# Output projection in 512-column products over paired weight chunks, and products without a reader in TensorE's waits before the experts

### What does this kernel compute?

```python
mix = jnp.concatenate([na_out, sw_out], axis=-1) @ w_out[l]      # (1024 x 1024) @ (1024 x 1024)
x = x + gate_a * rmsnorm(mix, g_post_mix[l])
h = rmsnorm(x, g_pre_ffn[l]) * (1.0 + scale_f) + shift_f
y = hierarchical_moe(h, ...)    # router logits (36 columns), top group, top-2 experts, then
                                # silu(t @ w_gate[e]) * (t @ w_up[e]) @ w_down[e], weighted
x = x + gate_f * rmsnorm(y, g_post_ffn[l])
```

### What was edited?

The four chunks of W_out are ordered 0, 2, 3, 1 in DRAM, and their buffers are renamed so that chunks 0 and 3 (columns 0 to 511 of the output) stand at one regular distance, and chunks 1 and 2 at another. All halves but the very first one take two chunks in one product of 512 columns. The first half keeps 256-column products, since its chunks arrive one by one. `keep_warm` issues f32 products of the identity with 512 columns of constants into a PSUM bank that nobody reads: 5, 1 and 4 around the last logits, 7 after the starts, 6 before the expert count is loaded.

```diff
--- before.py
+++ after.py
@@ -151,10 +151,12 @@
         grow = [sbt(f"grow{i}", [P, D], F32, 122 + 4 * i) for i in range(2)]
         gfin = sbt("gfin", [P, D], F32, 202)
 
-        WO = (138, 170, 154, 178)
+        WO = (138, 170, 178, 154)
         wof = [sbt(f"wof{i}", [P, K, CH], F32, WO[i]) for i in range(4)]
-        wol = [sbt(f"wol{i}", [P, K, CH], F32R, WO[i]) for i in range(4)]
-        woh = [sbt(f"woh{i}", [P, K, CH], F32R, (146, 10, 18, 162)[i]) for i in range(4)]
+        woh_far, wol_far = (sbt(n, [P, 2, 2 * K * CH], F32R, at) for n, at in (("woh_far", 146), ("wol_far", 138)))
+        woh_near, wol_near = (sbt(n, [P, 2, K * CH], F32R, at) for n, at in (("woh_near", 10), ("wol_near", 170)))
+        woh, wol = ([(far if c in (0, 3) else near)[:, c // 2, 0:K * CH].rearrange("p (k n) -> p k n", k=K) for c in range(4)]
+                    for far, near in ((woh_far, woh_near), (wol_far, wol_near)))
         ob = [sbt(f"ob{i}", [P, K, P], F32, 130 + 4 * i) for i in range(2)]
         mh = [sbt(f"mh{i}", [P, K, P], F32R, 90 + 4 * i) for i in range(2)]
         ml = [sbt(f"ml{i}", [P, K, P], F32R, 98 + 4 * i) for i in range(2)]
@@ -585,6 +587,11 @@
                     weigh(s - 1)
             weigh(STEPS - 1)
 
+            def keep_warm(bank, n):
+
+                for _ in range(n):
+                    pe.matmul(ps[:, bank, :], ident, kt[:, 0:512], start=True, stop=True)
+
             def h2_transposes(t):
                 pe.wait_ge(h2_ok, t + 1)
                 for k in range(K):
@@ -610,17 +617,27 @@
                     mm = pe.matmul(ps[:, 7, g:g + 1], red[t % 2][:, g, :], ones[:, 0:1], start=True, stop=True)
                 mm.then_inc(osum_mm, 1)
 
+            def mix_first():
+                for c in range(4):
+                    pe.wait_ge(wout_hi, c + 1)
+                    if c < 3:
+                        pe.wait_ge(wout_lo, K * (c + 1))
+                    else:
+                        pe.wait_ge(wlast_lo, 1)
+                    bank, half = ((0, 0), (1, 0), (1, 1), (0, 1))[c]
+                    dst = ps[:, bank, CH * half:CH * half + CH]
+                    for k in range(4):
+                        mm = three(dst, mh[0][:, k, :], ml[0][:, k, :], woh[c][:, k, :], wol[c][:, k, :], k == 0, k == 3)
+                return mm
+
             def mix_half(t, g):
-                for c in range(4):
-                    if t == 0 and g == 0:
-                        pe.wait_ge(wout_hi, c + 1)
-                        if c < 3:
-                            pe.wait_ge(wout_lo, K * (c + 1))
-                        else:
-                            pe.wait_ge(wlast_lo, 1)
-                    dst = ps[:, 2 * g + c // 2, CH * (c % 2):CH * (c % 2) + CH]
+                if t == 0 and g == 0:
+                    return mix_first()
+                for i, (hi, lo) in enumerate(((woh_far, wol_far), (woh_near, wol_near))):
+                    dst = ps[:, 2 * g + i, :].rearrange("p (c n) -> p c n", c=2)
                     for k in range(4 * g, 4 * g + 4):
-                        mm = three(dst, mh[t % 2][:, k, :], ml[t % 2][:, k, :], woh[c][:, k, :], wol[c][:, k, :], k == 4 * g, k == 4 * g + 3)
+                        cols = slice(CH * k, CH * k + CH)
+                        mm = three(dst, mh[t % 2][:, k, :], ml[t % 2][:, k, :], hi[:, :, cols], lo[:, :, cols], k == 4 * g, k == 4 * g + 3)
                 return mm
 
             for t in range(T):
@@ -642,9 +659,13 @@
                     logits(t - 2)
                 if t >= 1:
                     h2_transposes(t - 1)
+            pe.wait_ge(o_root, T)
+            keep_warm(7, 5)
             logits(T - 2)
             h2_transposes(T - 1)
+            keep_warm(7, 1)
             logits(T - 1)
+            keep_warm(7, 4)
 
 
             pe.wait_ge(r_pre, 1)
@@ -656,6 +677,8 @@
             pe.matmul(ps[:, 6, 32:32 + NE + LANES], rw[0:NE + 1, R_NBW:R_NBW + P], kt[0:NE + 1, C_BEFORE:C_BEFORE + NE + LANES], start=True, stop=True)
             pe.matmul(ps[0:NE, 6, 1:2], kt[0:NE, C_UPTO:C_UPTO + NE], rw[0:NE, R_NBW:R_NBW + 1], start=True, stop=True)
             pe.matmul(ps[0:NE, 6, 2:3], kt[0:NE, C_DOWN:C_DOWN + NE], rw[0:NE, R_NBW:R_NBW + 1], start=True, stop=True).then_inc(start_mm, 1)
+            pe.wait_ge(na_out, T)
+            keep_warm(0, 7)
 
             for i in range(16):
                 if i % 8 == 0:
@@ -667,6 +690,7 @@
             pe.matmul(ps[:, 4, 0:2 * MAXB], ones[0:NE, :], rw[0:NE, R_HIT:R_HIT + 2 * MAXB], start=True, stop=True).then_inc(next_mm, 1)
 
 
+            keep_warm(0, 6)
             pe.wait_ge(np_ok, 1)
             n_pairs = pe.value_load(btab[0:1, 0:1], min_val=NE // LANES - 2, max_val=MAXB // 2 - 2) + 2
 
@@ -1663,7 +1687,7 @@
         "w_mix_ada": a["w_ada"][0, :, :2 * D].reshape(K, P, 4, 512).transpose(2, 1, 0, 3),
         "w_ada": a["w_ada"][0, :, 2 * D:].reshape(2, 4, P, 8, 512).transpose(3, 0, 2, 1, 4).reshape(N_ADA, P, 4, 512),
         "w_in": chunks(a["w_in"][0], np.array([8, 6, 7, 4, 5, 0, 1, 2, 3])),
-        "w_out": chunks(a["w_out"][0], np.arange(4)),
+        "w_out": chunks(a["w_out"][0], np.array([0, 2, 3, 1])),
         "w_router": wr.reshape(K, P, 36).transpose(1, 0, 2),
         "w_gu": gu.reshape(NE, K, P, 2 * FF).transpose(0, 2, 1, 3),
         "w_down": a["w_down"][0].reshape(NE, 2, P, D).transpose(0, 2, 1, 3),
```

### Where does the old version spend its time?

The page is one execution under the profiler, slowest core; times in us unless marked ns, Lnnn a source line. Parts: engine busy times, 40 slices in busy tenths (PEclk is TensorE's granted clock), DMA queues, the critical chain, the costliest instruction groups (busy, mean ns, idle before and its releaser), DMA issues. The chain is left out here.

```text
span 947.5 us, 14738 instructions
## 1 busy us (share of the span) xinstructions
PE 836.0 (88%) x5354; PEld 565.3 (60%) x5354; DVE 459.9 (49%) x1121; ACT 328.6 (35%) x725; POOL 193.7 (20%) x293
## 2 busy tenths in 40 slices
PE   0799998999999999998899973699999899998944
PEld 0699998987766666668899963233333333332311
DVE  4784766451148887875867668011111111111128
ACT  0872011422048889885354430011111011111123
POOL 0000000000001101332100010245555355553200
PEclk9999998999999999998999975799999899998978
DMA  8901247842003333501122176299999999999767
GB/s 356 391 12 46 90 168 282 300 140 67 1 32 116 97 117 92 187 26 45 48 87 86 49 302 274 84 403 326 368 401 390 425 347 349 349 396 398 287 267 302
DMA packets 39736, 201.49 MB, mean 213 GB/s; under 512 B 10113, under 2 KB 10241, under 8 KB 26753
## 3 DMA queue, kind: packets, MB, share of 16 engines
q0 software_dynamic: 20736, 120.62, 32.8%
q1 hardware_dynamic: 18946, 80.15, 23.4%
HBM read 233.24 MB, written 23.07 MB: 271 GB/s over the span
## 5 line engine op out<-in xcount | busy, mean ns | idle before, releaser
L691 PE MATMUL ps<-wgu,xgT 128*64 128x512 f32 x768 | 177.7, 617 | 12.2 <-DMA wgu<-in_w_gu,ixg 10.2
L691 PEld LDWEIGHTS ps<-wgu,xgT 128*64 128x64 f32 x768 | 57.4, 142 | 128.7 <-issue 127.3
L401 PE MATMUL ps<-wh,hh 128*128 128x256 f32 x320 | 92.7, 290 | 4.6 <-ACT vraw L812 4.5
L402 PE MATMUL ps<-wh,hl 128*128 128x256 f32 x320 | 91.6, 286 | 0.0
L403 PE MATMUL ps<-wl,hh 128*128 128x256 f32 x320 | 91.5, 286 | 0.0
L1416 DVE COPY hidT<-ps 128x256 f32<-128x256 f32 x24 | 10.2, 424 | 164.4 <-PE ps L698 164.4
L711 PE MATMUL ps<-wd,hidT 128*64 128x512 f32 x384 | 87.7, 598 | 1.7 <-DVE hidT L1416 1.7
L401 PE MATMUL ps<-woh,mh 128*128 128x256 f32 x256 | 75.0, 293 | 4.1 <-ACT x L903 2.5
L1469 POOL COPY pb<-nsink 128x1 f32<-128x1 f32 x64 | 10.5, 199 | 332.7 <-PE ps L403 274.0
L403 PE MATMUL ps<-wol,mh 128*128 128x256 f32 x256 | 73.7, 288 | 0.0
L402 PE MATMUL ps<-woh,ml 128*128 128x256 f32 x256 | 73.6, 287 | 0.0
(11 more groups left out here) (221 smaller groups left out, 1588.7 us busy)
## 6 DMA issues: line engine op xcount, KB each, us to landing
adaC<-in_w_ada SPq DMA_DIRECT2D x16, 1024.0 KB, 5.1
wf<-in_w_in SPq DMA_DIRECT2D x9, 1024.0 KB, 5.4
wgu<-in_w_gu POOLq DMA_DIRECT2D x4, 2048.0 KB, 16.0
yab<-y_dram SPq DMA_DIRECT2D x8, 1024.0 KB, 13.4
adaA<-in_w_mix_ada SPq DMA_DIRECT2D x3, 2048.0 KB, 15.7
xs<-in_x SPq DMA_DIRECT2D x2, 2048.0 KB, 24.8
wof<-in_w_out SPq DMA_DIRECT2D x4, 1024.0 KB, 6.3
xb<-in_x SPq DMA_DIRECT2D x8, 512.0 KB, 4.2
```

What stands on the lines that cost most here:

```text
L401: pe.matmul(dst, ah, bh, start=first, stop=False)
L402: pe.matmul(dst, al, bh, start=False, stop=False)
L691: mm = pe.matmul(ps[rows, u, :], xgT[u][:, k, rows], wgu[u + 2 * h][:, k, :], start=(k == 0), stop=(k == K - 1))
```

### How fast was the old version?

| what | value |
|---|---|
| time, median of 3 runs (lowest, highest) | 946.32 us (945.27, 948.76) |
| profiled execution: time / span | 949.36 us / 947.5 us |
| PE, DVE, ACT, POOL busy over the span | 88%, 49%, 35%, 20% |
| granted TensorE clock, mean of the span | 0.948 |
| 470 to 550 us (projection, steady): granted clock | 1.00 |
| 550:560, 560:570, 570:580, 580:590, 590:600 us: PE busy | 4.44, 7.03, 3.20, 5.08, 3.08 us |
| the same stretches: granted clock | 0.75, 0.50, 0.50, 0.54, 0.63 |
| the same stretches: DVE busy | 6.89, 9.02, 8.84, 8.34, 1.78 us |
| end of VectorE's last table record (`recs`) | 587.61 us |
| 640:700 and 700:800 us (expert loop): PE busy, DMA share | 60.00 us, 0.95 and 95.52 us, 0.97 |
| `wgu` loads that TensorE waited for in the expert loop | 10.2 us in 5 waits |

### What was predicted before the run?

TensorE was taken to bound the projection, VectorE and a gather the routing behind it. Projection 4.2, table 1.4, transposes 1.0 and first block 2.9 sum to 9.5 us, less about 0.5: 937.3 us, range 932.5 to 942.5.

### Did it help?

New time over old: 0.994, so faster.

The changed kernel takes 941.26 us (median of 5; 939.71 to 942.86). The kernel before, run beside it, takes 948.28 us (945.27 to 948.76). The ratio is 0.994 with an interval of 0.9914 to 0.9966: 5.7 us less, between 3.2 and 8.2 us (the medians themselves differ by 7.0). The forecast was 9.0 us less (937.3 from 946.32), a ratio of 0.9905, which lies outside this interval, though 941.26 lies in the upper end of the range that was given for the time.

The account below looks back on a forecast made before the run.

Parts of the forecast that it names:

- TensorE's clock behind the routing: Behind the projection: TensorE idles at granted clock 0.50; products without a reader fill its gaps so later work runs at full clock.
- TensorE bounds the output projection: Output projection: TensorE sets the pace, so 360 paired products save 0.013 us each, 4.7 us, counted as 4.2 us.
- The price of the product: Output projection: two 256-column products cost 0.240 us, the one 512-column product replacing them 0.227 us.
- Table, transposes and first block: After the counts, at full clock: table 1.4 us earlier, first transposes 1.0 us less, first gate and up block 2.9 us less.
- The rest of the routing: Routing's logits and counts: hidden behind VectorE, so no gain was counted for them.
- The way to a slower kernel: Before counts: clock drops anyway; seven and six products at 1.85 us each delay table 4, transposes 9 us; 951 us; slower 0.05.

### Why was the prediction wrong in size?

**The main cause of the measured gain is TensorE's clock behind the routing, as forecast.** With products that nobody reads in TensorE's waits, the granted clock is 1.00 from 580 us to the end of the first gate and up block, where the kernel before had 0.50 to 0.76 up to 605 us. The stretch from the last projection product to the end of that block takes 55.8 us in the three traces with these products and 60.3 to 60.9 us in the three without them. This rests on the traces; the times split the gain otherwise (see "What stays open"). Windows of the kernel before and of the changed one (columns: length, busy of PE, PEld, DVE, ACT, POOL with instructions, granted clock, DMA share, GB/s):

```profile
...
585.00:590.00 5.00, 5.00 (x27) 5.00 (x28) 3.83 (x10) 0.00 (x0) 0.00 (x0) 0.58 0.00 0
590.00:595.00 5.00, 1.11 (x9) 0.85 (x8) 1.39 (x7) 0.00 (x0) 1.45 (x3) 0.76 0.05 6
595.00:600.00 5.00, 1.97 (x8) 1.57 (x8) 0.40 (x1) 0.56 (x1) 1.21 (x2) 0.50 0.53 158
600.00:605.00 5.00, 4.65 (x12) 1.48 (x14) 0.29 (x1) 0.03 (x1) 1.01 (x1) 0.50 0.28 79
...
```

```profile
...
585.00:590.00 5.00, 4.63 (x24) 3.28 (x25) 2.80 (x14) 0.00 (x0) 0.48 (x2) 1.00 0.00 0
590.00:595.00 5.00, 3.91 (x15) 1.88 (x14) 0.00 (x0) 0.00 (x0) 2.00 (x3) 1.00 0.46 125
595.00:600.00 5.00, 4.01 (x21) 1.39 (x21) 0.69 (x1) 0.59 (x1) 1.19 (x2) 1.00 0.37 111
600.00:605.00 5.00, 4.39 (x24) 1.72 (x20) 1.00 (x2) 0.96 (x2) 0.58 (x2) 1.00 0.01 3
...
```

Of the 4.7 us between these two traces the first block gives 2.9 (9.99 to 7.09), the first transposes 0.9 (1.97 to 1.09) and the table 0.9; 0.2 come ahead of the counts and 0.2 go lost in the gather. Next to this the projection gives 1.5 us as a mean of three traces each, and 0.3 in the profiled execution.

**The step that failed: "TensorE bounds the output projection", and so 4.2 us for it.** The prediction took the missing gaps between TensorE's products for a bound and charged each pair of products its 0.013 us. The traces place 1.5 us there, and 0.3 in the profiled execution. The price of the product was right: 0.240 us for two narrow products, 0.227 for a wide one. But what sets the pace is a ring of VectorE and ScalarE over one tile: add the halves, square and root, scale, add x, split the next operand, square and root, scale to h2, add the shift, reduce twice for the next tile, and add the halves again. VectorE's additions from the first to the seventh tile span 88.98 to 89.03 us with narrow products and 89.00 to 89.37 us with wide ones. TensorE does the same work sooner and then waits 0.93 us for ScalarE's copy of h2 instead of 0.42:

```profile
...
488.38 1.98 PE L609 MATMUL ps<-wrt,h2T 128*128 128x36 f32 x16 [0.93 <-ACT h2T L943]
...
```

```profile
...
490.64 1.98 PE L602 MATMUL ps<-wrt,h2T 128*128 128x36 f32 x16 [0.42 <-ACT h2T L919]
...
```

The first row is of the changed kernel and the second of the one before. Width shows clearly only in the last tile, whose addition does wait for TensorE: 14.3 to 14.5 us after its forerunner with narrow products, 12.83 with wide ones (two of three traces). The first tile's addition waits for TensorE too, but its distance from the first product differs by 1.0 us between two executions of the kernel before (13.87 and 14.91) and hides what width gives there. With the addition of the shift (1.2 us of VectorE's work per tile) taken out of the ring, TensorE became the bound in the last three tiles, and wide products were worth 3.0 us, twice as much. The trace of the kernel before showed this already: the additions wait for ScalarE tile after tile and only the last for TensorE, and TensorE's small waits of 0.4 us name ScalarE. The additions of the last two tiles before the change:

```profile
...
535.64 1.28 DVE L1230 SCALAR_TENSOR_TENSOR x<-ps,small,x 128x1024 f32<-128x1024 f32 x1 [1.30 <-ACT x L903]
549.98 1.28 DVE L1230 SCALAR_TENSOR_TENSOR x<-ps,small,x 128x1024 f32<-128x1024 f32 x1 [4.40 <-PE ps L403]
...
```

TensorE's busy share of 98% in the projection (19.58 of the 20 us in 480:500) says that an engine has little slack in a stage, and not that it sets the stage's pace.

**Why the profiled execution shows only 0.3 us of it.** In the changed kernel's trace the granted clock was 0.83 in 500:510, behind a wait of 0.93 us. TensorE's small sums there came 16.83 us apart, where a tile of the ring takes 15.24, and the sixth tile's addition waited for TensorE too, 14.44 us after its forerunner instead of 14.07. TensorE had not caught up by the last tile (13.99 us). The other two kernels with wide products waited 0.95 and 0.96 us at the same place and kept 1.00. So this loss belongs to that execution.

**The ring's slow pace has a visible part that isn't arithmetic.** In tiles 0 to 3 VectorE's product to h2 takes 2.44 to 2.52 us, in the tiles behind them 1.28, as here in the changed kernel, with GpSimd's preparation of a later tile ahead of it:

```profile
...
482.06 2.45 DVE L1270 SCALAR_TENSOR_TENSOR h<-x,small,mods 128x1024 f32<-128x1024 f32 x1
...
512.54 1.28 DVE L1270 SCALAR_TENSOR_TENSOR h<-x,small,mods 128x1024 f32<-128x1024 f32 x1
...
```

```profile
...
481.53 1.90 POOL L1520 TENSOR_TENSOR ob<-ot,vt 128x1024 f32<-128x1024 f32 x1 [13.34 <-DVE ml L1228]
...
```

GpSimd works from 481.53 to 483.43, VectorE's instruction begins in it at 482.06 and ends at 484.51; where GpSimd has nothing left to prepare, the ring takes 14.07 us instead of 15.24, a difference as large as that between 2.45 and 1.28, 1.17 us. The Trainium skill, page "SBUF — State Buffer", section "SBUF: two separate sides", says that of a VectorE operation with two SBUF inputs and a GpSimd operation that reads SBUF, the one that starts first holds a shared pair of ports for its whole instruction and the other waits. The trace agrees in kind, as the VectorE instruction ends 1.08 us after GpSimd's, a little less than the 1.28 us that it takes alone. No run here moved GpSimd's work away, so that this would speed up the ring was not tried.

**Table, transposes and first block were forecast at 5.3 us and gave 4.7.** In the profiled pair the miss is the table, forecast at 1.4 us. Half of its products wait for VectorE's last record; behind it TensorE took 3.1 us before (587.61 to 590.73) and 2.2 us after, 0.9 less. Those products take 2.00 us at the full clock and start 0.2 us after the record, so no more than 0.9 of the 3.1 us could go; part of them ran at the full clock before too (granted clock 0.58 in 585:590 and 0.76 in 590:595). How the gain is shared out differs between executions: in the second trace of the kernel before the same remainder took 4.1 us and the first block 8.88, at nearly the same whole stretch (60.26 us).

**The rest of the routing held.** Logits and counts are hidden behind VectorE: without the ten products around the last logits the stretch is 55.83 us, the same as with them. The way to a slower kernel that the prediction named, a clock that drops in the 5 us before the counts, began as described: 0.53 in 570:575 in the changed kernel and 0.50 without the ten. But the clock came back during the seven products, which took 7.85 or 9.11 us and not 13, so they ended before or just when the table's first half was due.

**The products do not secure the clock each time.** In the run with narrow products and without the addition of the shift, the twenty-three stood in the same places, and still the granted clock was 0.79 in 590:595 and 0.86 in 595:600, and the first block took 8.74 us:

```profile
...
593.00 8.74 PE L703 MATMUL ps<-wgu,xgT 128*64 128x512 f32 x32 [0.99 <-DVE xgT L1417]
...
```

In the other four traces with readerless products it took 7.09. How often this happens is not known.

**What stays open.** Wide products alone took 3.8 us (2.5 to 5.2) off the time, while their traces place 1.5; readerless products alone took 2.7 us (1.4 to 4.1) off, while the trace places 4.7. So by the times alone the projection's 4.2 us would not be the term that failed; it is the traces that say so. Together, 6.5 us, they agree with the 5.7 of the change and with the 6.2 that the traces place (4.7 and 1.5). The profiled execution with wide products alone has a span of 941.9 us, 4.2 less than the mean of the two traces of the kernel before: 2.0 of it lie in the projection, and 1.9 in the expert loop and 0.8 behind it, while the routing gives 0.5 back. Of the twelve times with readerless products alone nine lie at 942.2 to 944.9 us and three at 947.3 to 948.5; no trace shows what those three lost. The loop differs by 3.6 us between two executions of the same kernel (293.14 and 289.58 for the kernel before) and hides differences of this size; whether it has to do with the products' form is not shown.

**On the price of a product.** The Trainium skill, page "TensorE: Matmul & The Clock Gate", section "Wait — 56ns, not 53.3ns?", gives N / 2.4 GHz + about 2.5 ns from start to start at the full clock, 215.7 ns for 512 columns; by that, as an estimate, one wide product would save under 3 ns over two narrow ones. The trace has 227 and 240 ns for these f32r products, 13 ns of saving, and the measurement decides.

### What carries over to other kernels?

Before a gain per product is multiplied by their number, look at the engine that closes each tile: measure the distance of one repeated instruction there and see what ended its wait; if it waits for another engine in all tiles but the last, a faster product buys little more than that last tile. Where TensorE stands for microseconds ahead of a serial chain of its own, products without a reader pay if they end before the operands arrive. Place them right ahead of the work that is to be fast: here, for the stretch up to the first block, thirteen did all that twenty-three did.

### What did the runs show of the hardware?

The lower clock level does not follow from the length of the wait alone. Weight waits of 2.88 and 3.01 us in one execution of the kernel before were followed by blocks of 8.47 and 8.78 us, and one of 3.03 us in the changed kernel by a block at full speed (7.09 us). A wait of 2.98 us was followed by 7.09 us with wide products alone and by 8.78 us in the changed kernel without its ten products around the last logits. The kernel before (second trace) and the changed kernel:

```profile
...
881.07 8.78 PE L691 MATMUL ps<-wgu,xgT 128*64 128x512 f32 x32 [3.01 <-DMA wgu<-in_w_gu,ixg]
...
```

```profile
...
875.98 7.09 PE L715 MATMUL ps<-wgu,xgT 128*64 128x512 f32 x32 [3.03 <-DMA wgu<-in_w_gu,ixg]
...
```

This also is a source of spread between executions: the first trace of the kernel before has blocks of 9.92 and 9.78 us in the loop, the changed kernel one of 8.78 us.
